# Decay sums, decay rows and key products at the head of the even step, with a new order of GpSimd's work, in a two-layer DeltaNet and GLA trunk

### Which function is being tuned?

```python
def hybrid_layer(x, ...):                       # twice, DEPTH = 2
    dn_q, dn_k, dn_v, dn_z, dn_b, dn_a, g_q, g_k, g_v, g_z, g_r = _split(x @ w_in, IN_SIZES)
    cq, ck, cv = silu(causal_short_conv(concat(dn_q, dn_k, dn_v), conv_w))   # 4 taps
    q, k = l2norm(cq) * DN_DK ** -0.5, l2norm(ck)                            # 4 heads of 128
    g = -exp(dn_a_log) * softplus(dn_a + dn_dt_bias); beta = sigmoid(dn_b)
    o_dn = head_rms_norm(gated_delta_rule_chunked(q, k, cv, g, beta)) * silu(dn_z)
    o_gla = head_rms_norm(gla_chunked(g_q, g_k, g_v, log_f)) * silu(g_z)
    return layer_norm(DEEPNORM_ALPHA * x + concat(o_dn, o_gla) @ w_out)

def gated_delta_rule_chunked(q, k, v, g, beta):
    G = cumsum(g)                               # decay sums within a chunk
    decay = exp(G_i - G_j) for i >= j
    lower = eye + strict(k_beta @ k.T * decay)  # key products with the decay
    u, w = triangular_solve(lower, [v * beta, k_beta * exp(G)])
    attn = (q @ k.T) * decay
    # then from chunk to chunk: v_new = u - w S; o = q exp(G) S + attn v_new; S = S exp(G_last) + k_dec v_new
```

### Which lines change?

Five things are done. The decay sums (`CUM`) get bank `RA` in place of `TB`; TensorE computes them and the decay rows ahead of the first projection, and the keys' products right behind it. VectorE turns the sums into exponents at the end of the odd step before, ahead of `vp`, and makes `V` ahead of the state; ScalarE exponentiates the decay rows ahead of `zb`. GpSimd begins the solve ahead of the norm's scales and does them within it; the squares of the queries are done in two halves, one within the solve, one right behind it. ScalarE calls Silu on a spare column ahead of `Z`, which brings the table load there. On VectorE `kh` comes between the two passes of the layer norm.

```diff
@@ bank_order, even step
-        tb = (("CUM", pre1), ("KHT", main), ("OGT", main))
+        tb = (("KHT", main), ("OGT", main))
...
-    ra = (("ZM", main), ("O2", main), ("GA", main))
+    ra = (("CUM", pre1), ("ZM", main), ("O2", main), ("GA", main))
@@ pool_prog
+            def squares_q(it, half):
+                e.wait_ge(*a_read("CV%d" % half, it))
+                q = qT[:, (it // 2 + 1) % 2, 2 * half:2 * half + 2]
+                tt(sqs[:, 2 * half:2 * half + 2], q, q, ALU.mult).then_inc(S["sqq_ready"], 1)
@@ pool_prog, even step (join is cut in two: join_first to Pq, join_second from Pq to Wq)
                     row_scale(c - 1)
+                    if pre1:
+                        e.wait_ge(S["vq_in"], 16 * (b + 1))
+                        stepped(e.tensor_copy(out=Wq[:, 1:240:34], in_=Vq[:, 1:240:34]))
+                        join_pairs()
+                        e.wait_ge(*filled("tb", "KSUM", it - 1))
+                        squares_q(it, 0)
                     if main:
                         norm_scale_D(c)
+                    if pre1:
+                        join_first(4)
                     if main:
                         norm_scale_G(c)
...
                     if pre1:
-                        e.wait_ge(S["vq_in"], 16 * (b + 1))
-                        stepped(e.tensor_copy(out=Wq[:, 1:240:34], in_=Vq[:, 1:240:34]))
-                        join_pairs()
...
-                        join(4)
-                        join(8)
+                        join_second(4)
+                        join_first(8)
+                        join_second(8)
                         e.tensor_copy(out=Xq[:], in_=...).then_inc(S["sol_ready"], 1)
+                        squares_q(it, 1)
@@ pool_prog, odd step, behind the mask of V
-                        tt(sqs[:], qT[:, b % 2], qT[:, b % 2], ALU.mult).then_inc(S["sqq_ready"], 1)
@@ pe_prog, even step
                     if pre1:
-                        pj(it, 0, b, Q_, 0)
-                        bank_free("tb", "CUM", it)
+                        bank_free("ra", "CUM", it)
                         e.wait_ge(S["g3_ready"], b + 1)
...                     # 3 + 3 products of g3, into RA and no longer TB
                         decay_rows(it, 0)
                         decay_rows(it, 1)
-                    if main:
-                        z_of(c)
-                    if pre1:
-                        pj(it, 1, b, Q_, 256)
-                    if main:
-                        s_and_o2(c)
-                    if pre1:
+                        pj(it, 0, b, Q_, 0)
                         cross(it, 0, "KK", lambda h: kT[:, h, 0:128])
                         cross(it, 1, "KK", lambda h: kT[:, h, 128:256])
+                    if main:
+                        z_of(c)
+                    if pre1:
+                        pj(it, 1, b, Q_, 256)
+                    if main:
+                        s_and_o2(c)
@@ act_prog, even step (zb_of now behind the exponentials of both ET)
                         raw_evac("PJ1", it)
+                    act(spare[:], mhalf[:, 0:1], AF.Silu)
                     if tok:
                         evac("Z", it, zD[:, n % 2], h4(a_bank("Z", it)[:, :]), AF.Silu)
@@ dve_prog (o1_scale and state now behind V; norm is cut in centre and scale, kh between them)
+            def sums_of_g(it):
+                b = it // 2 + 1
+                e.wait_ge(*filled("ra", "CUM", it))
+                e.wait_ge(S["neglbr_ready"], b + 1)
+                stt(cc[:], RA[:, 0:8], -1.0, neglbr[:], ALU.mult, ALU.subtract).then_inc(S["cc_ready"], 1)
+                e.tensor_copy(out=ein[:, 0:16], in_=RA[:, 0:16])
+                e.wait_ge(S["cc_ready"], b + 1)
+                tt(ein[:, 16:24], RA[:, 8:16], cc[:], ALU.add).then_inc(S["ra_read"], 1)
@@ dve_prog, end of the odd step
                     if main:
                         residual(c, 0)
+                    if stages(it + 1)[2]:
+                        sums_of_g(it + 1)
                     if pre2:
                         e.wait_ge(*filled("tb", "VTR", it))
```

More of the change, by code:

```diff
@@ L235, in build @@
         rstd = sb("rstd", [128, 1])
+        spare = sb("spare", [128, 1])
         def ps(name):
@@ L513, in join_pairs, with join_first @@
                            q_ap(s1, 512, 16, [[4, 4], [2, 2], [1, 2]]), ALU.add))
-            def join(s):
+            def join_first(s):
                 n, d = 8 // s, 2 * s * 17
@@ L523, in join, with join_second @@
                 pair_sums(s, n * s * s, Pq[:, 0:n * s * s], [[1, n * s * s]])
+            def join_second(s):
+                n, d = 8 // s, 2 * s * 17
                 for g in range(n):
@@ L580, in pool_prog @@
                         halo_out("PJ1", it)
-                    if pre2:
-                        e.wait_ge(*a_read("CV1", it - 1))
-                        e.wait_ge(*filled("tb", "KSUM", it - 2))
-                        tt(sqs[:], qT[:, b % 2], qT[:, b % 2], ALU.mult).then_inc(S["sqq_ready"], 1)
                     if pre2:
@@ L897, in pe_prog @@
                     if pre1:
-                        pj(it, 0, b, Q_, 0)
-                        bank_free("tb", "CUM", it)
+                        bank_free("ra", "CUM", it)
                         e.wait_ge(S["g3_ready"], b + 1)
                         for j in range(3):
-                            mm(TB[:, 0:8], maskLE_bf[:], g3[:, j, :], start=(j == 0), stop=(j == 2))
+                            mm(RA[:, 0:8], maskLE_bf[:], g3[:, j, :], start=(j == 0), stop=(j == 2))
                         for j in range(3):
-                            ins = mm(TB[:, 8:16], ones_bf[:].broadcast_to([128, 128]), g3[:, j, :], start=(j == 0), stop=(j == 2))
-                        ins.then_inc(S["tb_filled"], 1)
-                    if pre1:
+                            ins = mm(RA[:, 8:16], ones_bf[:].broadcast_to([128, 128]), g3[:, j, :], start=(j == 0), stop=(j == 2))
+                        ins.then_inc(S["ra_filled"], 1)
                         decay_rows(it, 0)
                         decay_rows(it, 1)
+                        pj(it, 0, b, Q_, 0)
+                        cross(it, 0, "KK", lambda h: kT[:, h, 0:128])
+                        cross(it, 1, "KK", lambda h: kT[:, h, 128:256])
                     if main:
@@ L914, in pe_prog @@
                         s_and_o2(c)
-                    if pre1:
-                        cross(it, 0, "KK", lambda h: kT[:, h, 0:128])
-                        cross(it, 1, "KK", lambda h: kT[:, h, 128:256])
                     if tok:
@@ L973, in pe_prog @@
                         bank_free("tb", "QSUM", it)
-                        e.wait_ge(S["sqq_ready"], b + 1)
+                        e.wait_ge(S["sqq_ready"], 2 * b + 2)
                         for j in range(8):
@@ L1129, in act_prog @@
                     if pre1:
-                        e.wait_ge(*emptied("tb", "CUM", it))
+                        e.wait_ge(*emptied("ra", "CUM", it))
                         act(E[:, b % 2, 0:24], ein[:], AF.Exp).then_inc(S["E_ready"], 1)
-                    if main:
-                        zb_of(c)
-                    if pre1:
                         for cc_ in range(2):
@@ L1140, in act_prog @@
                             ins.then_inc(S["i%d_read" % cc_], 1)
+                    if main:
+                        zb_of(c)
+                    if pre1:
                         raw_evac("PJ1", it)
+                    act(spare[:], mhalf[:, 0:1], AF.Silu)
                     if tok:
@@ L1262, in raw_evac, with centre, scale @@
                 e.tensor_copy(out=raw[:, u % 2, :, 4:260], in_=h2(a_bank(name, it)[:, :])).then_inc(a_sem(name, it, "read"), 1)
-            def norm(r):
+            def centre(r):
+                z = xr[:, r % 2, :]
+                e.wait_ge(S["mv_ready"], r + 1)
+                e.wait_ge(S["ln_in"], 32 * (layer(r) + 1))
+                stt(z, z, mv[:, 0:1], lng[:], ALU.subtract, ALU.mult).then_inc(S["ln_centred"], 1)
+            def scale(r):
                 z = xr[:, r % 2, :]
                 e.wait_ge(S["rstd_ready"], r + 1)
-                e.wait_ge(S["ln_in"], 32 * (layer(r) + 1))
-                stt(z, z, mv[:, 0:1], lng[:], ALU.subtract, ALU.mult).then_inc(S["ln_centred"], 1)
                 e.wait_ge(S["ln_centred"], r + 1)
@@ L1394, in dve_prog @@
                     if pre1:
[L1395 to L1400, removed]
                         raw_evac("PJ0", it)
+                        for cc_ in range(2):
+                            e.wait_ge(*filled("i%d" % cc_, "KK", it))
+                            stt(V[:, cc_], h4(I[cc_][:, :]), -1.0, ET[:, cc_], ALU.mult, ALU.mult).then_inc(S["i%d_read" % cc_], 1)
                     if main:
@@ L1404, in dve_prog @@
                         state(c)
[L1405 to L1408, removed]
                     if main:
@@ L1424, in dve_prog @@
                     if 0 <= c - 1 < NU:
-                        norm(c - 1)
```

(3 more changed lines are left out.)

### Where does the old version spend its time?

One profiled execution on the slowest core, in us unless ns is written; L12 is line 12 of the kernel. 1 busy time (PEld: TensorE's weight loads), 2 busy tenths in 40 slices (PEclk: granted clock), 3 DMA queues, 4 the chain that ended last, 5 costly groups with the idle time before them and its releaser, 6 DMA issues.

```text
span 1225.8 us, 34405 instructions; the slowest of 8 cores (1209.3 to 1225.8 us)
## 1 busy us (share of the span) xinstructions
PE 999.5 (82%) x12145; PEld 732.8 (60%) x12240; DVE 600.5 (49%) x1211; ACT 547.0 (45%) x1475; POOL 507.4 (41%) x1031
## 2 busy tenths in 40 slices
PE   3757889898989899796786688989898989988772
PEld 2535667666666666564564466666666766766541
DVE  2402546465355546345274254555555554646554
ACT  2414454453535455263352343636364545445241
POOL 5450534435162635317237154361716262433511
PEclk9877999899899999798899798989999999989896
DMA  8698231313122221616516583122222212131210
GB/s 122 100 120 121 62 76 46 84 47 70 43 57 60 53 66 43 109 38 95 110 46 89 98 147 86 47 59 54 60 68 59 55 42 71 38 75 38 57 52 35
DMA packets 134596, 85.77 MB, mean 70 GB/s; under 512 B 86528, under 2 KB 121504, under 8 KB 134432
## 3 DMA queue, kind: packets, MB, share of 16 engines
q1 hardware_dynamic: 110896, 56.18, 17.7%
q0 software_dynamic: 23536, 27.38, 16.6%
HBM read 83.13 MB, written 27.80 MB: 90 GB/s over the span
## 4 chain that ended last, share of the span: by engine, by line
PE 38%; POOL 17%; issue 14%; DMA 13%; ACT 12%; DVE 3%; SPq 1%; POOLq 1%; ACTq 0%; DVEq 0%
PE A L646 22%; PE I L646 11%; POOL s L366 10%; DMA XY<-wd 5%; DMA w<-w_in 4%; DMA wd<-Xq 3%; ACT ET L1055 3%; ACT gA L1055 2%; ACT L1055 2%; ACT og L1055 2%; DVE xr L1255 1%; PE TB L646 1%; ACT oT L1055 1%; PE RO L646 1%; PE RA L646 1%
## 5 line engine op out<-in xcount | busy, mean ns | idle before, releaser
L646 PE MATMUL A<-xT,w 128*128 128x256 bf16 (+1 forms) x2176 | 290.7, 292 | 30.7 <-ACT zD L1055 12.2
L646 PEld LDWEIGHTS A<-xT,w 128*128 128x128 bf16 (+1 forms) x2176 | 216.5, 104 | 78.9 <-issue 37.5
L646 PE MATMUL A<-w,xT 128*128 128x512 bf16 x704 | 176.5, 394 | 37.4 <-DMA w<-w_in 30.9
L646 PEld LDWEIGHTS A<-w,xT 128*128 128x128 bf16 x768 | 72.6, 101 | 109.8 <-issue 44.8
L646 PE MATMUL A<-w,oT 128*128 128x512 bf16 x481 | 119.6, 392 | 17.6 <-DMA w<-w_out 6.5
L646 PE MATMUL A<-raw,dgw 128*128 128x256 f32 x768 | 121.8, 301 | 3.3 <-issue 1.5
L646 PEld LDWEIGHTS A<-raw,dgw 128*128 128x128 f32 x768 | 103.0, 193 | 13.3 <-issue 6.0
L366 POOL TENSOR_TENSOR rs<-vv,mhalf 128x4 f32<-128x4 f32 x64 | 95.9, 1498 | 9.5 <-POOL vv L366 0.4
L1494 DVE TENSOR_TENSOR_SCAN gB<-keep,gA 128x512 f32<-128x512 bf16 x16 | 19.7, 1229 | 153.6 <-ACT gA L1055 153.6
L646 PEld LDWEIGHTS A<-w,oT 128*128 128x128 bf16 x512 | 48.0, 100 | 70.0 <-issue 26.7
L366 POOL TENSOR_TENSOR g<-sp,nA 128x8 f32<-128x8 f32 (+1 forms) x32 | 5.8, 202 | 196.0 <-ACT sp L1055 196.0
(11 more groups left out here) (182 smaller groups left out, 2146.3 us busy)
## 6 DMA issues: line engine op xcount, KB each, us to landing
xr<-x SPq DMA_DIRECT2D x32, 512.0 KB, 5.1
w<-w_in POOLq DMA_DIRECT2D x14, 1024.0 KB, 14.3
xa<-x POOLq DMA_DIRECT2D x32, 256.0 KB, 3.9
vd<-V SPq DMA_DIRECT2D x32, 256.0 KB, 2.6
XY<-wd SPq DMA_DIRECT2D x32, 256.0 KB, 4.7
x<-xr SPq DMA_DIRECT2D x16, 512.0 KB, 3.0
y<-xr SPq DMA_DIRECT2D x16, 512.0 KB, 2.6
w<-w_out POOLq DMA_DIRECT2D x4, 1024.0 KB, 18.3
```

The lines of the kernel that those rows point to most:

```text
L646: return e.matmul(out, lhsT=lhsT, rhs=rhs, start=start, stop=stop)
```

### What were the times without the change?

| what | value |
|---|---|
| measured, 3 runs | median 1226.36 us (1221.99 to 1253.16) |
| the profiled execution | 1227.33 us, span of its slowest core 1225.8 us |
| busy: PE, DVE, ACT, POOL | 999.5, 600.5, 547.0, 507.4 us |
| one pair of steps, head to head in the chain of waits | 905.3 to 972.4 us |
| first to last instruction of `join_pairs` on POOL, with the copy ahead of it | 926.29 to 928.56 us |
| first product to last sum of `join(4)` / `join(8)` | 928.70 to 931.67 / 931.81 to 938.62 us |
| one `sqs<-qT` / both masks of `V` on POOL | 1.89 / 2.50 us |
| scale of the norm of GLA's half (`vv`, `rs`) on POOL | 923.24 to 925.78 us, behind a wait of 1.64 us for ACT |
| landing of `vd<-V` / `Vq<-vd` (median) | 2.6 / 2.8 us |
| landing of `wd<-Xq` / `XY<-wd` in that pair | 2.62 / 4.82 us |

### What happened to the run time?

Faster: a run takes 2.8% less time than it did.

The changed kernel takes 1188.69 us (median; 1186.36 to 1210.12), the kernel before 1224.17 us in the runs beside it: a ratio of 0.972 (0.967 to 0.977).

What follows compares the result with a forecast made beforehand. TensorE was taken to bound the steady pairs, held up by GpSimd's chain where the change acts. Some 13 steady pairs gave 46 us, pairs with weight loads 2 us: 1226 - 48 = 1178 us, between 1156 and 1200.

Steps and rivals of the forecast that it cites:

- the waits for the squares and for XY: TensorE's waits on GpSimd's chain, 46.5 and 24.5 us in all; the squares' goes whole, XY comes about 3.5 us earlier.
- V's way through DRAM: V made early, through DRAM (0.4 + 2.6 + 0.6 + 2.8 us), brings Vq at about 917.5 us.
- the shorter waits of the even step: TensorE's waits for key products 0.53, Silu's table 0.8, kh 0.46, residual 0.52 us go, but XY sets the pair.
- A gain of 3.5 us in a steady pair, 13 times: Products with XY at about 945.1 instead of 948.6 us, in some 13 steady pairs: 46 us.
- Scales of the norm behind `Vq` and the solve's first steps: GpSimd: if Vq comes late, norm outputs and output projection follow, 1.5 us in 16 pairs: 1250 us; slower, chance 0.02.
- 2 us for the pairs with weights: Pairs with weight loads, whose waits are 38.8 us, keep most of them and gain 2 us together.

### Why was the prediction right in size and wrong in its cause?

**The main cause.** What made the kernel faster by 34 us of 1224 (ratio 0.972) is that TensorE hardly waits in the even step any more. Before, it waited there in a pair 0.52 us for the residual, 0.19 for `vp`, 0.53 for the decay's exponentials and 0.82 for `zD`, 2.06 us together and 35.9 us over the whole span; after, none of the four is over 0.5 us in the whole span. ScalarE's sums of GLA's half lie behind those waits, and GpSimd's solve, XY (the inverse on its way back through DRAM) and the end of the pair behind the sums. With GpSimd's whole program put back and all the rest of the change kept, the kernel took 1186.8 us, ratio 0.965 (0.959 to 0.970); over ten steady pairs on each of the eight cores the sums came 2.4 us earlier than before the change, the solve began 2.9 us earlier and the pair was 2.6 us shorter.

Two parts of it were priced. The decay sums, decay rows, key products and V at the head, with GpSimd's program, Silu's table load and `kh` as before, give 1197.4 us, ratio 0.978 (0.974 to 0.983), 25 to 27 us. The key products and V give nothing of that: with them put back, and only GpSimd's program undone besides, 1187.2 us. Silu's table load ahead of `Z` and `kh` between the norm's passes give the other 10.6 us, as long as GpSimd's order is the old one. No run separated these two, but the timelines show that both count: with them undone the sums came 1.0 us later, and the norm's second pass ran beside GpSimd's scale of GLA's half, which took 2.05 us instead of 1.01.

**That the waits for the squares and for XY would be removed by GpSimd's order, and that this is the gain.** The step that failed. The squares' wait did go, from 46.5 to 1.4 us, and `Xq` came 3.1 us earlier behind the head of a pair, where 3.5 us was forecast; V's way through DRAM was met too (Vq at 12.5 us, forecast 12.2). But the forecast left ScalarE's sums where they had been and let the shorter waits of the even step count for nothing, since TensorE would only come earlier to XY. They moved the sums, and the sums moved XY: with GpSimd's old order `Xq` came 2.8 us earlier in the mean of the steady pairs, with the new order 2.3. What the forecast gave to GpSimd's order the head had done. With GpSimd's order, Silu's early load and `kh`'s new place, but without the head, the kernel took 1241.2 us, 1.3% more than before: VectorE got V no earlier, GpSimd stood 5.8 us in front of `Vq`, and the scales of the norm stood behind it.

**A gain of 3.5 us in a steady pair, 13 times.** Mis-sized in both factors. The steady pairs are 11, and gave 22.7 us together on the slowest core and 26.0 in the mean of the cores, 2.1 to 2.4 us each. XY landed 2.3 us earlier in the mean, and TensorE, held back by the new wait for `og` (3.6 us in the mean) and by a lower clock behind it, came to it only as it landed; in one pair the products with XY came 2.5 us earlier, and 1.0 us of that went into a wait for `ktok`.

**Scales of the norm behind `Vq` and the solve's first steps, 1.5 us in each pair, as the way to a slower kernel.** The mechanism was right and it was there: the wait for `og` rose from 10.1 to 66.3 us. It did not make the time, since it stands ahead of the wait for XY and takes its place. With both scales done at once behind the first join that wait fell to 28.6 us, XY's rose from 21.8 to 69.9 us, and the kernel took 1205 us, 16 us more. Of these 16 us, 8.0 lie in the steady pairs and 7.3 in the end of the program. In the steady pairs the products with XY began no later (42.0 us behind the head in both), and the 0.9 us that a pair lost arose in the 8 us from there, of which TensorE spent 3.56 us at the lower level of its clock against 0.04. What makes the 7.3 us at the end was not isolated; a wait of 5.4 us for XY stands there, against 1.1.

**The rest: 2 us for the pairs with weights, nothing elsewhere.** Wrong in each part, and with luck in the sum: the steady pairs fell 20 to 23 us short of their 46, and the other stretches gave 16 to 17 us instead of 2. The three pairs in which the second layer's weights arrive gave 13.9 us on the slowest core (10.5 in the mean), the end of the program 9.4 (7.3), and the start took 6.2 (2.0). The gain at the end is mostly GpSimd's order: 83.3 us with it and 88.1 without, in the mean, where the wait for the last squares was 5.3 us. The gain in the pairs with weights is there without GpSimd's order too (226.2 against 227.3 us in the mean); which part of the head makes it was not isolated. The cause of the longer start stays open. The decay sums do wait for GpSimd's `g` there (4.09 and 2.94 us), but they do so with GpSimd's program put back as well, and that start was shorter than before the change (141.7 against 143.3 us in the mean, and before the change its cores differ by 7 us).

The forecast of 1178 us was 11 us low and its range held the time, but 46 of its 48 us stood on a cause that the runs refute.

### What carries over to other kernels?

When a change shortens several chains at once, take each chain to the point where they meet and ask which one would have moved without the edit that is credited: here one engine's work stood behind a sum that another edit had already made earlier. An independent piece of work that is put ahead of short, urgent ones (a norm's scales) pays only if its input has landed; the same order was free behind a fast head (1188.7 against 1186.8 us) and cost 17 us behind a slow one. When two waits follow one another and both chains end together, removing the first only moves it into the second.

### What did the runs show of the hardware?

A wait of TensorE costs more than its length where the granted clock falls behind it. In the changed kernel, windows ahead of and behind a wait of 2.39 us for `og` (columns: window, its length, busy time and instructions of PE, its weight loads, DVE, ACT and POOL, then the granted clock as a share of 2.4 GHz, the DMA share and GB/s):

```profile
890.00:895.50 5.50, 5.11 (x42) 3.32 (x41) 5.21 (x10) 3.65 (x13) 4.80 (x8) 1.00 0.02 4
899.00:904.00 5.00, 4.92 (x32) 3.65 (x33) 0.69 (x1) 1.85 (x3) 4.22 (x6) 0.66 0.00 0
904.00:909.00 5.00, 5.00 (x56) 4.03 (x55) 3.70 (x6) 1.20 (x3) 4.44 (x8) 1.00 0.13 16
```

The mean of 0.66 is a mix of the two levels, 1.2 and 2.4 GHz. A projection of 16 products takes 1.91 us at the upper one and took 3.52 us behind a wait of 3.44 us for `og` in another pair. The clock does not fall behind every wait: before the change, in the pair at 905 us, the waits of 2.90 us for the squares and of 1.59 us for XY are followed by a projection of 1.91 us and by products with XY of 1.09 us, as at the upper level.

Small operations of GpSimd were stretched when they began while VectorE ran a pass of the layer norm. The scale `rs<-vv` of GLA's half, on 4 columns, took 2.05 us in all of 80 steady pairs before the change (in the pair at 905 us from 923.73 us on, with the pass from 923.64), and 1.01 us in all of 80 in the changed kernel. There `vv<-ssq,qn` took 1.18 us instead of 0.20 from 891.71 us on, while the norm's first pass ran, and that pass, begun at 891.00 us beside GpSimd's squares, took 1.82 us instead of 1.28. A scale that had begun at 893.03 us, 0.3 us ahead of the second pass, was not stretched (1.02 us).

The Trainium skill, page "SBUF — State Buffer", section "🔬 SBUF: two separate sides", says that VectorE with two inputs from SBUF and a GpSimd operation that reads SBUF share one pair of ports as an exclusive lock, held for a whole instruction; these rows agree with it in direction, and no run here took the lock apart.

The table load that Silu needs stood behind the wait for `Z` and not in the idle time ahead of it: before the change, ScalarE's timeline has it 1.28 us long behind 1.86 us of idleness, with `zD` behind it:

```profile
915.99 1.28 ACT L1055 ACT_TABLE_LOAD   x1 [1.86 <-PE A L646]
```

The Trainium skill, page "ScalarE: Activation LUTs", section "What ACT_TABLE_LOAD costs", states about 1283 ns for a load; the profile's mean over 34 loads is 1283 ns. In both profiles ScalarE's next instruction begins 0.01 us behind each load. The page before the change lists the same 34 loads, so the call on a spare column moved a load and added none.
